# Triangular inverse by block Gauss steps in place: one transpose and one product per level

## The diff under test

The state is now one matrix Y in place of A, X and Y. At each level VectorE masks the level's blocks N out of the state, TensorE transposes the state, ScalarE copies the transpose to C, TensorE forms C·N, and VectorE adds the product to the state; at the last level the identity is added too. The masks are transposed in the constants. GpSimd no longer masks the levels; in the RWKV loop VectorE applies the strict mask as it takes A out of PSUM (before, ScalarE copied it), in the gated delta loop GpSimd masks `n_E1` once a turn. In the gated delta loop the first level transposes `n_A` and the copy becomes the state. The weight stream between the steps comes in eighths of a piece (six products), twelve of them after twelve of the fourteen steps.

```diff
-            def inverse(Al, X, Y, Tt, it, between, after=None):
+            def inverse(first, state, N, C, C0, it, fill, after=None):
                 for lv in range(7):
-                    pe.wait_ge(s_al, 7 * it + lv + 1)
-                    if lv:
-                        pe.wait_ge(s_sy, 7 * it + lv)
+                    pe.wait_ge(s_inv, 9 * it + lv + 1)
                     for s_ in range(4):
-                        ins = T.matmul(pm[:, 0, s_ * P:(s_ + 1) * P], Al[lv % 2][:, s_, :], ident if lv == 0 else Y[:, s_, :],
-                                       start=True, stop=True)
-                    ins.then_inc(s_t1, 1)
-                    if lv == 0:
-                        continue
-                    between(lv)
-                    pe.wait_ge(s_t1o, 6 * it + lv)
-                    pe.wait_ge(s_sx, 6 * it + lv)
+                        ins = T.transpose(pm[:, 0, s_ * P:(s_ + 1) * P], (state if lv else first)[:, s_, :], ident)
+                    ins.then_inc(s_trn, 1)
+                    fill(2 * lv)
+                    pe.wait_ge(s_trno, 7 * it + lv + 1)
+                    pe.wait_ge(s_blk, 7 * it + lv + 1)
                     for s_ in range(4):
-                        ins = T.matmul(pm[:, 1, s_ * P:(s_ + 1) * P], X[:, s_, :], Tt[:, s_, :], start=True, stop=True)
-                    ins.then_inc(s_dy, 1)
-                    if lv < 6:
-                        for s_ in range(4):
-                            ins = T.matmul(pm[:, 2, s_ * P:(s_ + 1) * P], Tt[:, s_, :], X[:, s_, :], start=True, stop=True)
-                        ins.then_inc(s_dx, 1)
+                        ins = T.matmul(pm[:, 1, s_ * P:(s_ + 1) * P], (C if lv else C0)[:, s_, :], N[:, s_, :], start=True,
+                                       stop=True)
+                    ins.then_inc(s_prod, 1)
+                    fill(2 * lv + 1)
                     if after is not None:
                         after(lv)
+
+            EIGHTH = {0: 0, 1: 1, 2: 2, 4: 3, 5: 4, 6: 5, 7: 6, 8: 7, 9: 8, 10: 9, 11: 10, 12: 11}
...
-            def feed1_quarter(q, i, last):
-                feed1(5 + q // 2, i, last, ((0, SUB // 2), (SUB // 2, SUB))[q % 2])
+            def feed1_eighth(at, i, last):
+                if at in EIGHTH:
+                    q = EIGHTH[at]
+                    feed1(5 + q // 4, i, last, (q % 4 * 2, q % 4 * 2 + 2))
...
-            def solver(Tt, it, between, after=None):
-                for lv in range(1, 7):
-                    act.wait_ge(s_t1, 7 * it + lv + 1)
-                    A.activation(Tt.rearrange("p a b -> p (a b)"), pm[:, 0, :], ACT.Copy).then_inc(s_t1o, 1)
+            def solver(C0, C, it, between, after=None):
+                for lv in range(7):
+                    act.wait_ge(s_trn, 7 * it + lv + 1)
+                    A.activation((C if lv else C0).rearrange("p a b -> p (a b)"), pm[:, 0, :], ACT.Copy).then_inc(s_trno, 1)
                     between(lv)
...
-            def solver(Al, X, Y, it, between, after=None):
-                dve.wait_ge(s_t1, 7 * it + 1)
-                V.tensor_tensor(Y, pm[:, 0, :].rearrange("p (a b) -> p a b", a=4), bc(ident, 4), ALU.add).then_inc(s_sy, 1)
-                V.tensor_tensor(X, Al[0], bc(ident, 4), ALU.add).then_inc(s_sx, 1)
-                for lv in range(1, 7):
+            def solver(Y, N, it, between, after=None, turned_first=False):
+                for lv in range(7):
+                    dve.wait_ge(s_inv, 9 * it + lv + 1)
+                    if lv == 0 and turned_first:
+                        dve.wait_ge(s_trno, 7 * it + 1)
+                    V.tensor_tensor(N, Y, bc(levels[:, lv, :], 4), ALU.mult).then_inc(s_blk, 1)
                     between(lv)
-                    dve.wait_ge(s_sy, 7 * it + lv)
-                    dve.wait_ge(s_dy, 6 * it + lv)
-                    V.tensor_tensor(Y, Y, pm[:, 1, :].rearrange("p (a b) -> p a b", a=4), ALU.add).then_inc(s_sy, 1)
-                    if lv < 6:
-                        dve.wait_ge(s_sx, 6 * it + lv)
-                        dve.wait_ge(s_dx, 5 * it + lv)
-                        V.tensor_tensor(X, X, pm[:, 2, :].rearrange("p (a b) -> p a b", a=4), ALU.add).then_inc(s_sx, 1)
+                    if lv == 6:
+                        dve.wait_ge(s_inv, 9 * it + lv + 1)
+                        dve.wait_ge(s_trn, 7 * it + lv + 1)
+                        dve.wait_ge(s_blk, 7 * it + lv + 1)
+                        V.tensor_tensor(Y, Y, bc(ident, 4), ALU.add).then_inc(s_inv, 1)
+                    dve.wait_ge(s_inv, 9 * it + lv + (2 if lv == 6 else 1))
+                    dve.wait_ge(s_prod, 7 * it + lv + 1)
+                    V.tensor_tensor(Y, Y, pm[:, 1, :].rearrange("p (a b) -> p a b", a=4), ALU.add).then_inc(s_inv, 1)
                     if after is not None:
                         after(lv)
...
@@ rwkv, VectorE @@
-                dve.wait_ge(sem("s_rw_A"), p + 1)
+                for hd in range(2):
+                    dve.wait_ge(sem("s_rw_mA"), 2 * p + hd + 1)
+                    ins = V.tensor_tensor(r_Y[:, 2 * hd:2 * hd + 2, :], pm[:, hd, 0:S].rearrange("p (a b) -> p a b", a=2),
+                                          bc(con("strict"), 2), ALU.mult)
+                ins.then_inc(s_inv, 1)
@@ turn2, GpSimd @@
+                pool.wait_ge(sem("s_dn_E1"), i + 1)
+                G.tensor_tensor(n_E1, n_E1, n_low.unsqueeze(1).broadcast_to([P, 4, P]), ALU.mult).then_inc(sem("s_dn_E1m"), 1)
                 pool.wait_ge(sem("s_dn_E"), i + 1)
                 G.tensor_tensor(n_E2, n_E2, con("incl").unsqueeze(1).broadcast_to([P, 4, P]),
                                 ALU.mult).then_inc(sem("s_dn_E2"), 1)
-                pool.wait_ge(sem("s_dn_A"), i + 1)
-                level_masks(n_A, n_Al, i + RWKV_P)
```

More of the change, by code:

```diff
@@ L231, in program @@
         r_rhs, r_U = [v.rearrange("p (c t) -> p c t", c=NT) for v in (r_bt, r_kt)]
-        (r_T, r_al0), _ = areas(lw0, [(4, P), (4, P)])
-        (r_al1,), _ = areas(lw0 + 6 * S, [(4, P)])
-        r_Al = [r_al0, r_al1]
+        (r_C, r_al0), _ = areas(lw0, [(4, P), (4, P)])
+        r_N = r_al0
         (r_gates,), _ = areas(lw0, [(2 * S,)])
@@ L275, in program @@
             0, [(S,), (S,), (S,), (S,), (S,), (NT, P), (NT, 16), (NT, 16), (NT, 16), (1,)])
-        (n_qkv, n_sq, n_rn, n_v, n_kd, n_gs, n_E1, n_E2, n_A, n_QK, n_X, n_Y, n_r0, n_r1, n_S, n_ss, n_or), n_end = areas(
+        (n_qkv, n_sq, n_rn, n_v, n_kd, n_gs, n_E1, n_E2, n_A, n_QK, n_Y, n_low, n_r0, n_r1, n_S, n_ss, n_or), n_end = areas(
             L2, [(4, S), (512,), (512,), (4, P), (2, P), (2, S), (4, P), (4, P), (4, P), (4, P), (4, P),
-                 (4, P), (2, P), (2, P), (2, P), (4,), (4,)])
+                 (P,), (2, P), (2, P), (2, P), (4,), (4,)])
         (n_o,), _ = areas(n_end - 8 - 6 * P, [(4, P)])
@@ L285, in program @@
         n_at = L2 + 4 * S
-        (n_al0, n_al1), _ = areas(n_at, [(4, P), (4, P)])
-        n_Al = [n_al0, n_al1]
-        n_T = n_E1
+        (n_al0,), _ = areas(n_at, [(4, P)])
+        n_N, n_C = n_al0, n_E1
         n_yf = n_E2[:, :, :].rearrange("p (h c) t -> p h (c t)", h=2)
@@ L295, in program @@
         (q_b, q_c, q_cu, q_z, q_a), _ = areas(0, [(3, S), (3, S), (3, S + 2), (3, S), (3, S)])
-        solve = [sem(f"s_solve_{n}") for n in ("level", "t1", "t1_out", "dy", "dx", "y", "x")]
-        s_al, s_t1, s_t1o, s_dy, s_dx, s_sy, s_sx = solve
+        s_blk, s_trn, s_trno, s_prod, s_inv = [sem(f"s_inv_{n}") for n in ("block", "turned", "turned_out", "product", "state")]
         block = ctx.enter_context(nc.Block())
@@ L384, in _ @@
             G.memset(r_S[:, :], 0.0).then_inc(s_zero, 1)
[L386 to L393, removed]
             def rwkv(p, last=False):
-                pool.wait_ge(sem("s_rw_A"), p + 1)
-                level_masks(r_A, r_Al, p)
+                pool.wait_ge(sem("s_lora_in"), 5 + p)
                 if not last:
@@ L617, in rwkv @@
                         cols = slice(c * P, (c + 1) * P)
-                        T.matmul(pm[:, hd, c * P:(c + 1) * P], r_at[rows, cols], r_bt[rows, cols], start=True, stop=True)
+                        T.matmul(pm[:, hd, c * P:(c + 1) * P], r_bt[rows, cols], r_at[rows, cols], start=True, stop=True)
                         ins = T.matmul(pm[:, hd, (2 + c) * P:(3 + c) * P], r_kt[rows, cols], r_at[rows, cols], start=True,
@@ L633, in rwkv, with fill @@
                 pe.wait_ge(sem("s_rw_R"), 2 * p + 1)
-                def between(lv):
-                    feed1_quarter(lv - 1, p, last)
-                    if lv == 1:
+                def fill(at):
+                    feed1_eighth(at, p, last)
+                    if at == 2:
                         pe.wait_ge(sem("s_rw_R"), 2 * p + 2)
-                inverse(r_Al, r_X, r_Y, r_T, p, between, lambda lv: dsa(lv, p))
-                pe.wait_ge(s_sy, 7 * p + 7)
+                inverse(r_Y, r_Y, r_N, r_C, r_C, p, fill, lambda lv: dsa(lv, p))
+                pe.wait_ge(s_inv, 9 * p + 9)
```

(31 more changed lines are left out.)

## What the kernel has to compute

```python
kk = jnp.einsum('bnhik,bnhjk->bnhij', k, k)
a_strict = jnp.where(strict, beta[..., :, None] * kk * decay, 0.0)
rhs = jnp.concatenate([v * beta[..., None], k * (beta * jnp.exp(g))[..., None]], axis=-1)
sol = lax.linalg.triangular_solve(a_strict, rhs, left_side=True, lower=True, unit_diagonal=True)
```

```python
sa = jnp.einsum('bhvk,bhk->bhv', state, -kk_t)
state = (state * w_t[:, :, None, :] + sa[..., None] * b_t[:, :, None, :]
         + v_t[..., None] * k_t[:, :, None, :])
```

## Where the time went without the edit

| what | value |
|---|---|
| time before, median of 3 runs | 3466.63 us (3462.77 to 3467.14) |
| profiled execution, its own time | 3462.39 us |
| its span | 3460.4 us |
| TensorE busy | 3190.2 us (92%) |
| VectorE busy | 2013.0 us (58%) |
| ScalarE busy | 1544.9 us (45%) |
| GpSimd busy | 225.5 us (7%) |
| chain that ended last, by engine | PE 74%, DVE 12%, ACT 6%, issue 6%, DMA 1% |
| RWKV loop, 100 to 700 us | TensorE busy 90 to 93%, granted clock 0.97 to 1.00 |
| gated delta loop, 1700 to 2500 us | TensorE busy 89 to 94%, granted clock 0.95 to 1.00 |
| last turn of each loop, 700 to 800 and 2500 to 2600 us | TensorE busy 80% and 77%, granted clock 0.83 and 0.89 |

### Profiler output for the unedited kernel

One profiled execution on the slowest core, in us unless ns is written; L12 is line 12 of the kernel. 1 busy time (PEld: TensorE's weight loads), 2 busy tenths in 40 slices (PEclk: granted clock), 3 DMA queues, 4 the chain that ended last, 5 costly groups with the idle time before them and its releaser, 6 DMA issues.

```text
span 3460.4 us, 61699 instructions
## 1 busy us (share of the span) xinstructions
PE 3190.2 (92%) x23552; PEld 2983.3 (86%) x23552; DVE 2013.0 (58%) x2768; ACT 1544.9 (45%) x2121; POOL 225.5 (7%) x202
## 2 busy tenths in 40 slices
PE   7989989979999999998889898989979899999998
PEld 6888888869899977776888888988869899999998
DVE  5755555544455688888555655556544555555554
ACT  4433333324344476777534443434334444444443
POOL 0011111111000000000011100110010000000001
PEclk9999999989999999999899999999989999999999
DMA  5422222214556698998333333333325455555554
GB/s 191 140 91 81 81 82 77 87 39 130 152 167 185 212 344 316 362 329 324 114 107 115 109 114 110 111 109 122 104 68 168 153 178 185 180 175 183 183 182 140
DMA packets 231209, 544.68 MB, mean 157 GB/s; under 512 B 16768, under 2 KB 98944, under 8 KB 231040
## 3 DMA queue, kind: packets, MB, share of 16 engines
q1 hardware_dynamic: 229664, 537.99, 46.9%
q0 software_dynamic: 656, 2.49, 0.2%
q10 hardware_dynamic: 720, 1.74, 0.1%
HBM read 540.05 MB, written 2.10 MB: 157 GB/s over the span
## 4 chain that ended last, share of the span: by engine, by line
PE 74%; DVE 12%; ACT 6%; issue 6%; DMA 1%; DVEq 0%; POOL 0%; ACTq 0%; POOLq 0%; SPq 0%
PE gp L444 16%; PE gp L445 15%; PE gp L446 15%; ACT w_hi L1066 4%; PE pm L495 3%; DVE w_lo L1536 3%; PE gp L768 2%; PE gp L770 2%; PE gp L769 2%; PE pm L504 2%; PE pm L768 1%; PE pm L508 1%; PE pm L770 1%; PE pm L769 1%; PE pm L755 1%
## 5 line engine op out<-in xcount | busy, mean ns | idle before, releaser
L1536 DVE TENSOR_TENSOR w_lo<-stage,w_hi 128x1024 fp32r<-128x1024 f32 x1018 | 1250.1, 1235 | 959.8 <-ACT w_hi L1066 946.3
L1066 ACT ACTIVATE w_hi<-stage 128x1024 fp32r<-128x1024 f32 x1018 | 1072.0, 1057 | 878.6 <-PE gp L446 666.3
L444 PE MATMUL gp<-h_both,w_hi 128*128 128x256 f32 x4432 | 1298.3, 293 | 58.5 <-issue 19.4
L445 PE MATMUL gp<-h_both,w_hi 128*128 128x256 f32 x4432 | 1268.2, 286 | 0.0
L446 PE MATMUL gp<-h_both,w_lo 128*128 128x256 f32 x4432 | 1267.2, 286 | 0.0
L444 PEld LDWEIGHTS gp<-h_both,w_hi 128*128 128x128 f32 x4432 | 864.7, 195 | 83.6 <-issue 47.1
L445 PEld LDWEIGHTS gp<-h_both,w_hi 128*128 128x128 f32 x4432 | 865.4, 195 | 2.4 <-issue 1.7
L446 PEld LDWEIGHTS gp<-h_both,w_lo 128*128 128x128 f32 x4432 | 864.3, 195 | 0.0
L444 PE MATMUL gp<-y_both,w_hi 128*128 128x256 f32 x1024 | 291.8, 285 | 0.4 <-DVE y_both L1548 0.4
L445 PE MATMUL gp<-y_both,w_hi 128*128 128x256 f32 x1024 | 291.0, 284 | 0.0
L446 PE MATMUL gp<-y_both,w_lo 128*128 128x256 f32 x1024 | 290.9, 284 | 0.0
(11 more groups left out here) (472 smaller groups left out, 3721.3 us busy)
## 6 DMA issues: line engine op xcount, KB each, us to landing
stage<-in_stream SPq DMA_DIRECT2D x1018, 512.0 KB, 4.1
x<-in_x SPq DMA_DIRECT2D x4, 512.0 KB, 8.7
out<-arena SPq DMA_DIRECT2D x4, 512.0 KB, 2.6
arena<-in_lora POOLq DMA_DIRECT2D x8, 192.0 KB, 2.6
c<-in_c POOLq DMA_DIRECT2D x1, 896.0 KB, 4.7
c<-in_c ACTq DMA_DIRECT2D x1, 704.0 KB, 10.3
c<-in_c ACTq DMA_DIRECT2D x1, 640.0 KB, 7.8
vecs<-in_vecs ACTq DMA_DIRECT2D x1, 184.0 KB, 5.3
```

Source lines behind the costliest of these rows:

```text
L444: T.matmul(o, w_hi[:, slot, w], hi[:, k, :], start=first[t], stop=False)
L445: T.matmul(o, w_hi[:, slot, w], lo[:, k, :], start=False, stop=False)
L1066: A.activation(w_hi[:, slot, :], stage[:, k, :], ACT.Copy).then_inc(s_hi, 1)
L1536: V.tensor_tensor(w_lo[:, slot, :], stage[:, sub % SLOTS, :], w_hi[:, slot, :].bitcast(F32), ALU.subtract).then_inc(s_lo, 1)
```

## Forecast, written ahead of the run

TensorE's queue was taken as full around the inversions, losing time only where a step waits for the evacuation before it. Gains of 8 x 3.2 + 8 x 1.8 = 40 us gave 3426 us, between 3385 and 3458 us.

## Timing with the edit

Run time went down by 1.7%.

The changed kernel takes 3401.89 us (median of 4 runs, 3401.16 to 3402.27) against 3464.7 us for the kernel before (4 runs): ratio 0.9828, 95% interval 0.9816 to 0.9841, 62.8 us less. TensorE's busy time fell from 3190.2 to 3102.0 us and GpSimd's from 225.5 to 77.9 us; the mean granted clock is 0.971 against 0.970.

A forecast was written before the change was run, and what follows sets the result against it.

The forecast's parts named there:

- about 40 us forecast: All sixteen inversions: eight gated delta at 3.2 us and eight recurrent at 1.8 us gained, 40 us in all.
- about 6 us of issue per inversion: TensorE in each inversion: one product of three goes and another is halved, four transposes issuing in 0.66 us against 1.13 us.
- about 3.2 us in the gated delta loop: Net gain per gated delta inversion: shorter levels 1 to 6, less 1.8 us given back in level 0; about 3 us.
- 1.8 us in the RWKV loop: Gain per recurrent inversion, taken as 1.5 to 2 us; attention's VectorE work stands ahead of the next level's mask.
- levels 3 and 5, said to be set by the copy, both splits and the addition: Gated delta levels 1, 3 and 5: only the shorter transpose, about 0.5 us, leaves the path; 1.7 us for the three.
- levels 2 and 4: Gated delta levels 2, 4 and 6 become transpose, copy, product and addition: estimated 3.2 us, 1.1 us less each than 4.31.
- level 0: Gated delta's first level now needs transpose, copy, mask, product and addition: 3.8 us against 2.03, 1.8 us given back.
- The way to the other side: New gaps lower TensorE's clock: 6 us lost against 2.5 gained per inversion, 56 us, 3520 us; slower given 0.10.

## Review

### Why the prediction was right in direction and range, and what it missed

**The outcome and its cause.** The kernel is 62.8 us faster (3464.7 to 3401.9 us) against about 40 us forecast. The main cause is the shorter inversions, 36 us: 23.5 us in eight gated delta inversions (29.4 to 26.5 us each) and 12.6 us in eight RWKV ones (33.2 to 31.7 us). The second is the turn of the gated delta loop, 21 us (9.5 to 6.5 us, seven times), of which 4 us are lost again in the stretch behind it. The third is GpSimd's level masks, which are gone: 8.0 us ahead of the gated delta inversions and 4.0 us ahead of the RWKV ones. The last two, a net 29 us, the prediction did not have; some 4 us went the other way in stretches where the change does next to nothing. These sums are of the two profiled executions, which lie 60.6 us apart.

**Right: the inversion's arithmetic.** The prediction said that TensorE would lose about 6 us of issue per inversion but gain only about 3.2 us in the gated delta loop and 1.8 us in the RWKV loop, 40 us in all, because other steps would set the levels. Measured: 2.9 and 1.6 us, 36 us. By levels of the gated delta inversion: levels 3 and 5, said to be set by the copy, both splits and the addition, went from 4.71 to 4.15 us (0.56 us where the text has about 0.5; its sum took 1.7 us for three such levels, not 1.5) and level 1 from 4.98 to 4.15 us; levels 2 and 4 went from 4.31 and 4.33 to 3.29 us (forecast 3.2), level 6 from 4.22 to 3.36 us; level 0 from 2.03 to 4.09 us (forecast 3.8). So the mechanism held; the gain of levels 2, 4 and 6 and the price of level 0 came out a little worse than forecast.

**Shown for the gated delta loop: fewer products are not the gain as such.** With only the third product of a level and its addition left out of the kernel before, a gated delta level 2 took 4.32 us against 4.31; the product's 0.9 us turned into a 0.87 us wait for the other addition. With the change but the weight stream in quarters of a piece, level 2 took 3.76 us instead of 3.29, since the 0.78 us wait behind its second product stayed empty. The two parts need each other there: the product made the level's issue shorter, and the smaller pieces put the rest of the work into the waits that then appear.

**In the RWKV loop it is otherwise.** There the third product and its addition, left out alone, brought an inversion at full clock from 32.40 to 30.95 us, nearly the whole way to the 30.83 us of the change. The quarters cost nothing in the one RWKV inversion that kept a granted clock of 1.00 (30.74 us), but in the others the clock fell, and five of them took 34.9 us; 21 of the 33 us by which the kernel with quarters (3435.2 us) was slower lie in these inversions. The prediction gave no working for its 1.8 us here, so that it was near is partly luck.

**Missed: the program's length.** The step that failed is that the sum counted the sixteen inversions alone, as if everything between them stayed as it was. Before, TensorE's body of the gated delta loop was fetched anew each time that the loop went back to its start: 55 more instruction packets of 16 KB in all, some nine at each of six turns, and TensorE stood still for 1.6 to 2.8 us there; behind one such gap the granted clock was 0.50 for some 3 us. Sixty matrix instructions and sixty weight loads fewer (732 + 732 a turn against 792 + 792) ended it. That it comes with the length was shown from both sides: the kernel before, 80 instructions a turn shorter for want of the third product, was spared the fetch (6.51 us at the turn); the changed kernel with 31 small products hidden in an idle stretch had it again (9.1 us at the turn, 3415.3 us), and with 16 of them did not (3400.0 us). The trace of before had the signs: issue waits on TensorE that no semaphore ended, and packets on the instruction queue in the middle of a loop. The gain at the turn is not all kept: TensorE then comes to a later piece before VectorE has split it, and the stretch that starts with the sum of squares takes 0.5 us a turn longer (7.41 to 7.94 us). The same loss appears in the kernel before without the third product (7.90 us) and is gone in the changed kernel with 31 small products (7.46 us), so it goes with the fetch and not with the new inversion; the fetch spared is worth 17 us net.

The Trainium skill, in "Runtime: NRT & Kernel Launch", section "Instruction fetch mechanics", says that instructions come in blocks of 16 KiB and that a taken branch to a block outside the window that is held must wait for its fetch. The packets of 16 KB and the gap at the loop's back edge agree. It gives TensorE room for 2048 instructions; here a body of 1651 was refetched and one of 1592 was not, so what a loop may use was less than that. Why is open: adding instructions moved the end of the body as well as its length, and no run here separates the two.

**Missed, and smaller: GpSimd.** Its level masks ran beside VectorE's splits just ahead of the gated delta inversion: the pair took 3.45 us against 2.35, and the inversion started 1.0 us later. With the masks put back into the changed kernel the 3.45 us and the late start came back (7.76 us from the products of the keys to the inversion, against 6.76). In the RWKV loop TensorE waited 0.7 us a turn for GpSimd's first mask, and the inversion now starts 0.5 us earlier; that is read from the traces and was not tried. The Trainium skill, "SBUF — State Buffer", section "SBUF: two separate sides", says that the port which VectorE and GpSimd share is locked for a whole instruction and that the one which loses is blocked wholly. The trace of the run with the masks put back agrees: the first split, begun before the mask, took its usual 1.22 us; the second, begun while the first mask ran, took 2.31 us and ended 1.1 us after that mask; the masks took 2.2 us each, where GpSimd's products of this size took 1.3 us alone.

**Not borne out for this change: the clock.** The way to the other side was a falling clock in the new gaps, 3520 us. The waits of 0.9 to 1.6 us did come, but the mean granted clock over the span stayed at 0.97. In a gated delta inversion the product's eight instructions took 1.13 to 1.16 us, the time that they had at the high clock. In three of the first seven RWKV inversions the clock fell for a few us and they took 32.4 us instead of 30.8; before, four of them took 33.8 to 34.0 us instead of 32.4. The danger was real all the same: with the larger pieces in the same new inversion the clock did fall in the RWKV loop, to a mean of 0.95 from 100 to 700 us against 0.98.

### What to carry to other kernels

Count a step's cost along the chain that ends it: in the gated delta levels a removed product paid only where other work filled the wait that it had been hiding. When a change shortens or lengthens the program of an engine that runs a long loop, look at the instruction queue's packets inside the loop and at issue waits at its turn before and after; here some 60 instructions decided whether a turn cost 2 to 3 us more. Follow a gain into the next stretch, too: 4 of the 21 us were lost there to a wait for another engine. Work taken off an engine with time to spare may speed up a busy one that runs beside it. And before a total is taken for a confirmation, cut it into stretches: with GpSimd's masks put back the kernel took the 8 us more that were expected, by two costs of 8 us each and as much less elsewhere.

### What the runs showed of the hardware

TensorE's loop body was refetched at each turn at 1651 to 1653 instructions and not at 1592, at a price of 1.9 to 3.0 us a turn on average over the seven. 125 instructions of two satisfied waits each left TensorE idle for 11.3 us, at least 90 ns each, so they are no free padding; 31 products of 8 columns fitted into 4.0 us with 2.4 us to spare. The refetched turn is also the least regular stretch: 8.3 to 11.9 us before in the six turns that stay in the loop, 6.50 to 6.51 us after. VectorE's splits and GpSimd's masks ran by turns: a split of 1.22 us took 2.31 us when a mask was running as it began, and a mask of 1.3 us took 2.2 us.
